# Gated units in turns, layer steps begun inside the projection, and a head with smaller transfers, quartered weights and warm-up matmuls

**Profile.** How to read it: one execution, slowest core, us unless ns; L and a number is a source line. 1 busy time by engine, 2 the same in 40 slices (tenths; PEclk the granted TensorE clock), 3 DMA queues, 4 the chain that set the end, 5 groups by cost and what they waited for, 6 DMA issues and landing times.

```text
span 1271.2 us, 23013 instructions
## 1 busy us (share of the span) xinstructions
PE 1197.7 (94%) x8942; PEld 1137.7 (90%) x8942; DVE 886.3 (70%) x1539; ACT 659.6 (52%) x1008; POOL 85.3 (7%) x79
## 2 busy tenths in 40 slices
PE   6999989999989999999998898999999889999996
PEld 6998889888989899998996798999999868999996
DVE  5765565356656788778586677877775776788876
ACT  5763103234545565556564555555565645566553
POOL 0064214002001000000000010000000000000000
PEclk9999559899999999999997999999999989999998
DMA  9432011035525555545431245555373213455541
GB/s 362 160 131 67 1 34 50 1 124 170 170 71 182 189 206 201 198 167 193 163 100 43 75 154 199 198 198 198 134 243 132 96 38 111 156 210 203 198 165 50
DMA packets 37680, 182.40 MB, mean 143 GB/s; under 512 B 4320, under 2 KB 4592, under 8 KB 29296
## 3 DMA queue, kind: packets, MB, share of 16 engines
q1 hardware_dynamic: 36896, 178.63, 40.1%
q0 software_dynamic: 720, 2.88, 0.7%
HBM read 180.45 MB, written 1.05 MB: 143 GB/s over the span
## 4 chain that ended last, share of the span: by engine, by line
PE 68%; issue 16%; DVE 10%; ACT 4%; DMA 1%; POOL 1%; SPq 0%; POOLq 0%; DVEq 0%; ACTq 0%
PE ps L636 17%; PE ps L637 17%; PE ps L638 17%; DVE w_lo L1961 3%; PE ps L1039 3%; ACT w_hi L1444 1%; PE ps L1299 1%; DMA raw<-in_ffn_b 1%; PE ps L1139 1%; DVE arena L2572 1%; PE ps L1150 1%; POOL stat L1836 1%; PE ps L1149 1%; PE ps L1288 1%; PE ps L1325 1%
## 5 line engine op out<-in xcount | busy, mean ns | idle before, releaser
L1961 DVE TENSOR_TENSOR w_lo<-raw,w_hi 128x1024 fp32r<-128x1024 f32 (+4 forms) x243 | 383.6, 1587 | 112.2 <-ACT w_hi L1444 111.8
L636 PE MATMUL ps<-hT_hi,w_hi 128*128 128x256 f32 x1440 | 408.0, 283 | 16.9 <-DVE w_lo L1961 10.0
L637 PE MATMUL ps<-hT_lo,w_hi 128*128 128x256 f32 x1440 | 403.4, 280 | 0.0
L638 PE MATMUL ps<-hT_hi,w_lo 128*128 128x256 f32 x1440 | 403.1, 280 | 0.0
L1444 ACT ACTIVATE w_hi<-raw 128x1024 fp32r<-128x1024 f32 (+4 forms) x243 | 325.2, 1346 | 127.2 <-PE ps L638 115.3
L636 PEld LDWEIGHTS ps<-hT_hi,w_hi 128*128 128x128 f32 x1440 | 275.1, 191 | 23.0 <-issue 10.7
L638 PEld LDWEIGHTS ps<-hT_hi,w_lo 128*128 128x128 f32 x1440 | 275.0, 191 | 0.0
L637 PEld LDWEIGHTS ps<-hT_lo,w_hi 128*128 128x128 f32 x1440 | 274.8, 191 | 0.0
L636 PE MATMUL ps<-w_hi,hT_hi 128*128 128x378 f32 (+2 forms) x448 | 159.1, 355 | 15.2 <-DVE w_lo L1961 12.0
L638 PE MATMUL ps<-w_hi,hT_lo 128*128 128x378 f32 (+2 forms) x448 | 154.6, 345 | 0.0
L637 PE MATMUL ps<-w_lo,hT_hi 128*128 128x378 f32 (+2 forms) x448 | 154.5, 345 | 0.0
(11 more groups left out here) (341 smaller groups left out, 1415.0 us busy)
## 6 DMA issues: line engine op xcount, KB each, us to landing
raw<-in_ffn_b SPq DMA_DIRECT2D x63, 1024.0 KB, 5.7
raw<-in_ffn_b SPq DMA_DIRECT2D x63, 512.0 KB, 3.7
raw<-in_win SPq DMA_DIRECT2D x32, 756.0 KB, 4.5
raw<-in_win SPq DMA_DIRECT2D x20, 776.0 KB, 6.1
raw<-in_wo SPq DMA_DIRECT2D x24, 512.0 KB, 4.3
raw<-in_wk SPq DMA_DIRECT2D x8, 512.0 KB, 3.8
raw<-in_wv SPq DMA_DIRECT2D x8, 512.0 KB, 4.3
raw<-in_wout SPq DMA_DIRECT2D x8, 512.0 KB, 4.4
```

What stands on the lines that cost most here:

```text
L636: pe.matmul(out, a_hi_, b_hi, start=start, stop=False)
L637: pe.matmul(out, a_hi_, b_lo, start=False, stop=False)
L638: return pe.matmul(out, a_lo_, b_hi, start=False, stop=stop)
L1961: dve.tensor_tensor(w_lo[:, slot, lo:hi], raw[:, slot, lo:hi], w_hi[:, slot, lo:hi].bitcast(F32), ALU.subtract).then_inc(lo_done[part], 1)
```

**Starting point.**

| what | before |
|---|---|
| median time (three runs) | 1276.44 us |
| profiled execution | 1272.95 us, span 1271.2 us |
| TensorE matmul busy | 1197.7 us (94%) |
| VectorE / ScalarE / GpSimd busy | 886.3 (70%) / 659.6 (52%) / 85.3 us (7%) |
| mean granted TensorE clock | 0.95 |
| HBM read | 180.45 MB |

**Task.**

```python
def _gated_linear_chunked(q, k, v, log_f):
    gc = jnp.cumsum(log_f, axis=3)
    def step(state, inp):
        q_n, k_n, v_n, g_n = inp
        diff = g_n[:, :, :, None, :] - g_n[:, :, None, :, :]
        decay = jnp.exp(jnp.where(causal, diff, -jnp.inf))
        scores = jnp.einsum('bhcd,bhsd,bhcsd->bhcs', q_n, k_n, decay)
        o = jnp.einsum('bhcs,bhsv->bhcv', scores, v_n) + ...
        ...

def second_block(x, ...):
    for l in range(2):
        z = rms_norm(x, g_attn[l]) @ w_in[l]
        ...
        mix = jnp.concatenate([o_a.reshape(B, S, -1), o_b.reshape(B, S, -1), o_c.reshape(B, S, -1)], axis=-1)
        x = x + mix @ w_o[l]
        ...   # FFN
```

**Change tried.** At the head the gains come first, then half of x, the first weight half, the other half of x, the second weight half, and only then the identity and the other parameters. The first weight half is split in two quarters with a signal each. ScalarE runs one small activation, and TensorE five 512-column matmuls on zeros, before any data is there. In the gated units the matmuls of one level go in turn over the heads, two in a pair, four (two pairs at once) where heads have 32 rows; the mask product and the six additions become seven predicated copies into a zeroed tile. In the layers turned groups change order and begin inside chunk 6, steps 0 to 2 stand in and behind chunk 6, steps 3 to 6 in and behind chunk 7; the first two output tiles go to `a_hi`/`a_lo`, as `hT` is still read; the split of output chunk 1 moves from behind chunk 7 into steps 7 and 9.

```diff
-            sp.dma_start(res[:], x_d).then_inc(ld_x, 16)
-            sp.dma_start(consts[:, 0:CONSTS_FIRST], consts_d[:, 0:CONSTS_FIRST]).then_inc(ld_c, 16)
-            sp.dma_start(params[:], params_d).then_inc(ld_c, 16)
+            sp.dma_start(params[:, 0:GAINS], params_d[:, 0:GAINS]).then_inc(ld_gain, 16)
+            sp.dma_start(res[:, 0:4], x_d[:, 0:4]).then_inc(ld_x, 16)
+
+            def behind_the_first_weights():
+                sp.dma_start(res[:, 4:8], x_d[:, 4:8]).then_inc(ld_x2, 16)
+
+            def behind_the_first_chunk():
+                sp.dma_start(consts[:, 0:CONSTS_FIRST], consts_d[:, 0:CONSTS_FIRST]).then_inc(ld_c, 16)
+                sp.dma_start(params[:, GAINS:pn], params_d[:, GAINS:pn]).then_inc(ld_c, 16)
...
# TensorE, chunk 0 of the first projection
-                    chunk(i + c0, 0, n_ffn)
+                    early = c0 == C_IN and isinstance(i, int) and i == 0
+                    if early:
+                        pe.wait_ge(up_lo, 1)
+                    else:
+                        chunk(i + c0, 0, n_ffn)
...
                             low(k_left, k)
+                            if early and k == KT // 4:
+                                chunk(c0, 0)
...
-            pe.wait_ge(ld_c, 32)
+            pe.wait_ge(v_step, 2)
+            for _ in range(5):
+                pe.matmul(ps[:, 7, :], lat_w[:, 0:P], lat_w[:, 0:512], start=True, stop=True)
             columns(C_IN, IN_CHUNKS, IN_COLS, 0, 0, win_between, win_within)
...
# ScalarE, head
-            act.wait_ge(ld_c, 32)
-            for q in range(2):
-                high_pair(N_X, q)
-            split_part(0, 0, chunk_size(0), 0)
+            quarter_ = chunk_size(0) // 4
+            act.wait_ge(v_step, 1)
+            act.activation(lstat[:, 0:1], ones[:], ACT.Copy)
+            act.wait_ge(ld_gain, 16)
+            high_pair(N_X, 0)
+            act.wait_ge(landed[0][0], 16)
+            act.activation(w_hi[:, 0, 0:quarter_], raw[:, 0, 0:quarter_], ACT.Copy).then_inc(up_hi, 1)
+            high_pair(N_X, 1)
+            act.activation(w_hi[:, 0, quarter_:2 * quarter_], raw[:, 0, quarter_:2 * quarter_], ACT.Copy).then_inc(hi_done[0], 1)
...
# TensorE, gated units
-                if n >= 2:
-                    pe.wait_ge(m["dve_mask"], n - 1)
-                for h in range(2):
-                    r = slice(dim * (h0 + h), dim * (h0 + h) + dim)
-                    bank = 2 + 2 * (n % 2) + h
-                    for lev in range(6):
+                last = n + quad
+                if last >= 2:
+                    pe.wait_ge(m["dve_pT"], last - 1)
+                sides = [(slice(dim * h, dim * h + dim), bank) for h, bank in enumerate(score_banks(n))]
+                if quad:
+                    sides += [(slice(dim * h, dim * h + dim), bank) for h, bank in zip((2, 3), score_banks(n + 1))]
+                for lev in range(6):
+                    for r, bank in sides:
                         out = ps[:, bank, lev * CH:(lev + 1) * CH].rearrange("p (b m) -> p b m", m=32 >> lev)
                         pe.matmul(out, kX[u % 2][r, lev], half_of(qX[u % 2][r, lev], lev, "p"), start=True, stop=True)
+                for r, bank in sides:
                     ins = pe.matmul(ps[:, bank, 384:512], k[r], q[r], start=True, stop=True)
-                ins.then_inc(m["pe_sc"], 1)
+                ins.then_inc(m["pe_sc"], 2 if quad else 1)
...
# VectorE, gated units
-                s(dve.tensor_tensor(pM[n % 2], ps[:, b:b + 2, :], bc(K["halves"].unsqueeze(1), 2, 512), ALU.mult), m["dve_mask"])
...
                 for lev in range(6):
-                    dst = half_of(total, lev, "p h")
-                    s.fence()
-                    s(dve.tensor_tensor(dst, dst, pM[n % 2][:, :, lev * CH:(lev + 1) * CH].rearrange("p h (b m) -> p h b m", m=32 >> lev), ALU.add),
-                      m["dve_pT"] if lev == 5 else None)
+                    if lev:
+                        s.fence()
+                    cols, form = slice(lev * CH, (lev + 1) * CH), dict(m=32 >> lev)
+                    s(dve.copy_predicated(half_of(pM[n % 2], lev, "p h"),
+                                          bc(chosen[:, cols].rearrange("p (b m) -> p b m", **form).unsqueeze(1), 2, CH // form["m"], form["m"]),
+                                          scores[:, :, cols].rearrange("p h (b m) -> p h b m", **form)))
+                s.fence()
+                s(dve.copy_predicated(pM[n % 2], bc(chosen[:, 384:512].unsqueeze(1), 2, P), scores[:, :, 384:512]), m["dve_pT"])
...
# layers
-        LAYER_SPLITS = {8: (2, 0), 10: (2, 1), 12: (3, 0), 14: (3, 1), 16: (4, 0), 18: (4, 1)}
+        LAYER_SPLITS = {7: (1, 0), 8: (2, 0), 9: (1, 1), 10: (2, 1), 12: (3, 0), 14: (3, 1), 16: (4, 0), 18: (4, 1)}
+        LAYER_EARLY = 7
...
+        def o_of(hT, a, j):
+
+            return a[:, j] if j < 2 else hT[:, j]
...
# TensorE, between chunks
                     if i == 6:
-                        pe.wait_ge(l_["dve_hs"], l + 1)
-                        for n in (8, 9):
-                            pe.wait_ge(l_["act_tT"], 10 * l + n - 1)
-                            turn_group(n)
-                        step(0)
+                        step(2)
+                        step(3)
...
# TensorE, inside chunks
+                    if (i, quarter_) == (6, 1):
+                        pe.wait_ge(l_["dve_hd"], l + 1)
+                        later_groups(4)
+                        step(0)
                     if (i, quarter_) == (6, 2):
...
+                        later_groups(6)
+                        step(1)
+                    if (i, quarter_) == (6, 3):
+                        pe.wait_ge(l_["dve_hs"], l + 1)
+                        later_groups(8)
                     if i == 7:
-                        step(quarter_)
+                        step(quarter_ + 3)
                 columns(b, IN2_CHUNKS, IN2_COLS, IN_CHUNKS + l * IN2_CHUNKS, k, between, within)
-                pe.wait_ge(l_["act_tT"], 10 * (l + 1))
-                for i in range(4, LAYER_STEPS):
+                for i in range(LAYER_EARLY, LAYER_STEPS):
                     step(i)
...
# ScalarE and VectorE, behind chunk 7
-                    if i == 7:
-                        split_now(wo + 1)
```

More of the change, by code:

```diff
@@ L11 @@
 I32 = mybir.dt.int32
+U32 = mybir.dt.uint32
 AX_X = mybir.AxisListType.X
@@ L328, in hybrid_two_block_kernel @@
         up_hi, up_lo = sem("up_hi"), sem("up_lo")
+        ld_gain, ld_x2 = sem("ld_gain"), sem("ld_x2")
+        GAINS = int(np.prod(PARAMS["gains"]))
         z_out, sq_out, res_out = sem("z_out"), sem("sq_out"), sem("res_out")
@@ L416, in one @@
                 def one(c, slot, i):
+                    start = isinstance(c, int) and c == 0
                     if a and not (isinstance(c, int) and c < c0 + first_there):
                         first_half(c, slot, i)
+                    if start:
+                        behind_the_first_weights()
                     second_half(c, slot, i)
+                    if start:
+                        behind_the_first_chunk()
                 def first_parts(c):
@@ L536, in pair_ready @@
             if k == N_X:
-                eng.wait_ge(ld_x, 16)
+                eng.wait_ge(ld_x if q < 2 else ld_x2, 16)
             elif k == N_MEM:
@@ L579, in hybrid_two_block_kernel, with score_banks @@
         UNIT_PAIRS = [(u, h) for u, (t, g) in enumerate(UNITS) for h in ((0, 2) if g == 0 else (0,))]
-        def pairs_before(u):
-            return sum(n < u for n, _ in UNIT_PAIRS)
+        PAIRS_TO = [sum(of <= u for of, _ in UNIT_PAIRS) for u in range(len(UNITS))]
+        def score_banks(n):
+            return 2 + 2 * (n % 2), 3 + 2 * (n % 2)
         def turned(u):
@@ L616, in values_of @@
             return (i - 4) // 2 if i >= 4 and i % 2 == 0 and i - 3 < len(LAYER) else None
-        LAYER_SPLITS = {8: (2, 0), 10: (2, 1), 12: (3, 0), 14: (3, 1), 16: (4, 0), 18: (4, 1)}
+        LAYER_SPLITS = {7: (1, 0), 8: (2, 0), 9: (1, 1), 10: (2, 1), 12: (3, 0), 14: (3, 1), 16: (4, 0), 18: (4, 1)}
+        LAYER_EARLY = 7
         TOPK_AT = [2 * (TOPK // 8 + 1) * i // 12 for i in range(13)]
-        GROUPS = [(8 + 4 * g, t) for t in range(TT) for g in range(2)] + [(4 * g, t) for t in range(TT) for g in range(2)] + [(16, t) for t in range(TT)]
+        GROUPS = [(4 * g, t) for t in range(TT) for g in range(2)] + [(8 + 4 * g, t) for t in range(TT) for g in range(2)] + [(16, t) for t in range(TT)]
         def group_bank(n):
-            return 4 + n % 4 if n < 8 else n - 2
+            return 4 + n if n < 4 else 6 + n % 2
+        def o_of(hT, a, j):
+            return a[:, j] if j < 2 else hT[:, j]
         def pair_scores(j):
@@ L743, in square_rows, with output @@
                         ins.then_inc(used, 1)
-            def output(c0, k):
+            def output(c0, k, o_hi=None, o_lo=None):
                 i, kk = k // 2, k % 2
                 hi, lo = w(i % 2, 2048, D)
```

(96 more changed lines are left out.)

21 lines of the change are left out of this document (8 added, 13 removed).

**Outcome.** Run time went down by 0.99%.

| what | after |
|---|---|
| median time | 1265.37 us (20 runs, 1256.7 to 1274.46); the kernel before beside it 1279.51 us |
| ratio to before | 0.9901, 95% interval 0.9879 to 0.9924: some 12.7 us (0.0099 x 1279.51) faster |
| span of the profiled execution | 1254.9 us |
| TensorE / VectorE / ScalarE busy | 1174.3 (94%) / 879.2 (70%) / 660.4 us (53%) |
| mean granted TensorE clock | 0.961 |

The account below looks back on a forecast made before the run. The prediction took TensorE (94% busy) to bound the kernel and summed 1276.4 - 15 (gated units) - 5 (head) - 10 (layers) = 1246 us, range 1228 to 1264.

Parts of the forecast that it names:

- Gated units, minus 15 us: Score matmuls of the gated units: turns between row halves or quarters overlap them, 18 us less, about 3 returned.
- Layers, minus 10 us: Each layer: steps begun earlier fill TensorE's 3.5 us hole and may hold the clock, 4 to 6 us per layer.
- Head, minus 5 us: Kernel start: split first loads start TensorE about 3 us earlier, and the warm-up saves some 2 of the slow stretch.
- The strongest way to slower: Gated stage and projection: slow predicated copies and shared waits make VectorE the chain, earlier steps delay the projection; 1285 us.

**Why the prediction was wrong.**

The forecast was 1246 us, 30 us less than before, as a sum of 15 us in the gated units, 5 us at the head and 10 us in the layers. Measured were 12.7 us. By the stretches of the traces the three terms came to about 19, 0 and minus 7 us.

**The main cause of the measured gain** is that the score matmuls of different heads overlap when they are issued in turn. They use 64 or 32 of the 128 rows. Issued head after head they took 50.3 us of TensorE, in turn 19.9 us, both mostly at half clock (granted clock of the stage 0.51 and 0.56); the stage shrank from 57.9 to 39.2 us. With the gated units alone the kernel was at 0.9866 of the time before. With the same units, but the matmuls head after head, it was at 1.0034, and the score matmuls took 50.6 us.

*Gated units, minus 15 us: right in mechanism; two of its sizes were wrong and partly cancelled.* The step took the price of an overlapped matmul from others that alternate between two halves, 0.072 us at full clock, and doubled it for the half clock: 32 us. Measured were 19.9 us, as heads with 32 rows overlap four at a time (0.059 us a record in a full run of them) and not two, and pairs took 0.118 and not 0.144. So 30.4 us were saved where 18 were forecast. But 18.7 of them show in the stage: about 12 us went, where 3 had been allowed. TensorE's waits rose from 2.2 to 7.0 us, all for the last predicated copy, so the copies were not off the path as the step had it. The rest is time that lines of the listing shared with each other and that their sum counts twice: TensorE's whole busy time in the stage fell by 23.4 us (55.7 to 32.3), not by 30.4. That the term came out near the measurement is luck in part. The copies themselves took less than mask and sums had (20.1 us against 9.8 + 16.7).

*Layers, minus 10 us: wrong in sign; this is the step that failed most.* "Steps begun earlier fill the hole and may hold the clock" looked at TensorE alone. The hole was a wait for VectorE and ScalarE (3.5 us, while they split a weight chunk ahead of scores that were ready), and the steps were moved up on TensorE past work that stayed where it was on these two: the second index score (4.1 us) and the split of output chunk 0 (2.4 us) still came before step 2's softmax. Holes of 4.5 and 3.6 us stood then where one of 3.5 us had been, idle time rose from about 8.3 to 12.2 us a layer, and a layer took 95.0 us, against 91.0 to 92.3 in the traces of four kernels with the old schedule. With the layers' schedule undone the kernel was at 0.9871, with it at 0.9901. Moving the index score behind step 4 on VectorE took 1.7 us of idle time away, and putting the split of output chunk 1 back behind the projection about 2 us more, down to the old level; the layer stayed at 94 to 97 us since it then spent more time at half clock (granted clock 0.88 and 0.91 in the two layers, 0.93 before these moves). What the clock answered to there is open; it wasn't tried.

*Head, minus 5 us: the local step was half right, the sum wrong.* TensorE did start earlier, by 1.44 us and not by 3 (10.53 against 11.97 us), and the slow start was gone (0.18 us between the next matmuls, not 0.32), most likely by the warm-up, which was not tried alone. But the transfer queue was busy from 3 to 26 us either way, and chunk 2's second half landed no earlier (26.4 us, before 24.6). VectorE's split of that half stands ahead of the mean that the eviction of chunk 0 needs, so TensorE, ahead of its data, waited 2.6 us for the eviction, and the mixers began at 36.3 us as before (36.4). With the 2.2 MB of tables sent behind chunk 2 they began at 34.4 us in one trace; without that the start lay between 35.2 and 36.4 in seven traces, four of them with the new head. The prediction followed the first wait and didn't ask which wait came next.

*The strongest way to slower* (1285 us, VectorE as the chain and a delayed projection) didn't come: of its two parts the first cost some 5 us inside a stage that still shrank, the second about 7 us in the layers. By the stretches the layers miss the forecast by about 17 us and the head by 5, and the gated units beat it by about 4.

**What to carry to other kernels.**

Small matmuls that use a half or a quarter of the rows should be issued in turn over the row groups; the same instructions head after head cost 2.5 times as much TensorE time here (50.3 us against 19.9). Before a step is moved up on one engine, list what stands ahead of it on each of the other engines that it passes through: moving it on one queue alone turns one hole into two. An earlier start is worth only what the next wait leaves of it; follow the chain to the second and third limit (here the transfers and the order on VectorE) before the gain is added to the sum.

**What the runs showed of the hardware that was not expected.**

In the steady part of the FFNs TensorE runs at one of two rates, though the granted clock is 1.00 in both. Windows of 90 us inside the second FFN, before and with the gated units alone (us, TensorE and its weight load, VectorE, ScalarE, GpSimd busy us with counts, clock, DMA):

```profile
800.00:890.00 90.00, 90.00 (x797) 90.00 (x796) 72.24 (x101) 52.24 (x67) 0.00 (x0) 1.00 0.54 194
```

```profile
778.00:868.00 90.00, 90.00 (x766) 90.00 (x765) 70.33 (x99) 50.76 (x66) 0.00 (x0) 1.00 0.52 191
```

The code is the same, and 797 or 766 matmuls (0.113 or 0.117 us each) fit in. Of 24 such passes in the eight traces 19 had 796 or 797 and five 766 or 767; a stretch between the layers with a slow pass was 248 to 250 us long, with a fast one 242 to 244 us. Slow passes turned up in kernels of every kind, so they blur comparisons of whole times; what sets the rate is open. The other surprise is how cheap a wait can be taken away without any gain: when the two pieces of work in the layers were moved back, about 3.5 us of idle time a layer went, and the granted clock fell from 0.93 to 0.88 and 0.91 at once.
